# Decoder layer on one core: first out-projection block by seven products, low-row products of three blocks first, last down weights by column halves

**Profiler page.** How to read it: one execution, slowest core, us unless ns; L and a number is a source line. 1 busy time by engine, 2 the same in 40 slices (tenths; PEclk the granted TensorE clock), 3 DMA queues, 4 the chain that set the end, 5 groups by cost and what they waited for, 6 DMA issues and landing times.

```text
span 1467.2 us, 16603 instructions
## 1 busy us (share of the span) xinstructions
PE 1237.6 (84%) x6978; PEld 693.4 (47%) x6978; DVE 381.6 (26%) x799; ACT 234.2 (16%) x539; POOL 15.1 (1%) x78
## 2 busy tenths in 40 slices
PE   7999999999999999658879977858868587776965
PEld 6889886766648854113234423314233142322421
DVE  3096420074585441110111111110111102011114
ACT  2101120144620122101011111001010011100112
POOL 1000000000001000000000000000000000000000
PEclk9999999999999999778979999989989798898988
DMA  9855464344337489999999999999999999999995
GB/s 310 235 172 172 135 210 133 99 114 115 78 124 230 172 340 415 428 428 427 426 428 428 407 427 428 427 427 427 427 427 428 428 427 428 427 428 427 427 427 229
DMA packets 108267, 480.29 MB, mean 327 GB/s; under 512 B 16460, under 2 KB 82208, under 8 KB 82720
## 3 DMA queue, kind: packets, MB, share of 16 engines
q1 hardware_dynamic: 99824, 477.58, 82.3%
q10 hardware_dynamic: 8368, 1.62, 0.7%
HBM read 477.09 MB, written 2.10 MB: 327 GB/s over the span
## 4 chain that ended last, share of the span: by engine, by line
PE 55%; DMA 42%; DVE 2%; ACT 1%; issue 1%; DVEq 0%; SPq 0%; ACTq 0%
DMA ring<-in_expert_w_up_dram 36%; PE PS L969 13%; PE PS L1247 10%; PE PS L1092 5%; DMA spare<-in_expert_w_up_dram 5%; PE PS L958 4%; PE PS L1234 4%; PE PS L992 3%; PE PS L1069 2%; PE PS L1363 2%; PE PS L1225 2%; PE PS L1298 1%; PE PS L1044 1%; PE PS L1281 1%; PE PS L802 1%; PE PS L1373 1%
## 5 line engine op out<-in xcount | busy, mean ns | idle before, releaser
L1247 PE MATMUL PS<-ring,XG 128*32 128x512 f32 x1312 | 233.1, 764 | 136.4 <-DMA ring<-in_expert_w_up_dram 116.0
L1247 PEld LDWEIGHTS PS<-ring,XG 128*32 128x32 f32 x1312 | 57.2, 135 | 265.1 <-issue 261.6
L969 PE MATMUL PS<-hT,ring 128*128 128x256 f32 x704 | 153.0, 379 | 0.0
L969 PEld LDWEIGHTS PS<-hT,ring 128*128 128x128 f32 x704 | 133.6, 190 | 18.5 <-issue 0.5
L2422 DVE TENSOR_TENSOR x<-PS,x 128x1024 f32<-128x1024 f32 x48 | 58.6, 1224 | 225.6 <-PE PS L1298 224.4
L1234 PE MATMUL PS<-ring,XG 128*64 128x512 f32 x192 | 91.4, 633 | 20.7 <-DMA ring<-in_expert_w_up_dram 17.1
L2581 DVE TENSOR_TENSOR hTe<-PS,sg 128x128 f32<-128x128 f32 (+1 forms) x31 | 9.9, 319 | 356.1 <-ACT sg L1905 355.9
L1247 PE MATMUL PS<-spare,XG 128*32 128x512 f32 x208 | 68.1, 814 | 35.6 <-DMA ring<-in_expert_w_up_dram 35.6
L1893 ACT ACTIVATE Hs<-PS 128x512 f32<-128x512 f32 x31 | 18.5, 597 | 495.9 <-PE PS L1247 371.6
L1298 PE MATMUL PS<-Y,SW 128*128 128x512 f32 (+2 forms) x176 | 89.0, 617 | 0.0
L1236 PE MATMUL PS<-ring,XG 128*64 128x512 f32 x176 | 86.4, 648 | 0.0
(11 more groups left out here) (408 smaller groups left out, 1274.9 us busy)
## 6 DMA issues: line engine op xcount, KB each, us to landing
ring<-in_expert_w_up_dram SPq DMA_DIRECT2D x55, 2048.0 KB, 23.0
ring<-in_expert_w_gate_dram SPq DMA_DIRECT2D x54, 2048.0 KB, 26.8
ring<-in_expert_w_down_dram SPq DMA_DIRECT2D x53, 2048.0 KB, 26.1
ring<-in_w_in_dram SPq DMA_DIRECT2D x21, 2048.0 KB, 9.6
spare<-in_expert_w_down_dram SPq DMA_DIRECT2D x10, 2048.0 KB, 27.2
spare<-in_expert_w_gate_dram SPq DMA_DIRECT2D x9, 2048.0 KB, 26.5
spare<-in_expert_w_up_dram SPq DMA_DIRECT2D x9, 2048.0 KB, 22.7
ring<-in_w_out_dram SPq DMA_DIRECT2D x32, 256.0 KB, 7.1
```

Source lines behind the costliest of these rows:

```text
L969: mm = pe.matmul(dst, lhs, rhs, start=(k == 0), stop=(k == DK - 1))
L1247: mm = pe.matmul(PS[r:r + 32, 0, :], XG[:, part, 4 * c + j, column:column + 32], weight_rows(slots[u], 4 * (c % 2) + j), start=(c == 0 and ...
```

**Starting point.**

| what | value |
|---|---|
| time, median of 3 | 1469.86 us |
| profiled execution: its own time | 1469.09 us |
| profiled execution: span | 1467.2 us |
| PE busy | 1237.6 us (84%) |
| DVE busy | 381.6 us (26%) |
| ACT busy | 234.2 us (16%) |
| mean granted PE clock | 0.929 |
| HBM read | 477.09 MB |
| HBM rate from 587 us to 1430 us (40 slices of 36.7 us) | 407 to 428 GB/s |
| chain that ended last | PE 55%, DMA 42%, DVE 2% |

**Reference program.**

```python
    # end of hybrid_mixer: attention heads (1024), mLSTM (512), conv (512) side by side
    return jnp.concatenate([a_out, hm, c], axis=-1) @ w_out          # (256 x 2048) @ (2048 x 2048)
...
    h = rmsnorm(x, ffn_norm_g[l])
    # hier_moe: 32 experts, each token goes to 2; per expert (2048 x 512), (2048 x 512), (512 x 2048)
    hb = jax.nn.silu(xb @ w_gate[e]) * (xb @ w_up[e])
    return (hb @ w_down[e]) * wt[:, None].astype(xb.dtype)
...
    return rmsnorm(x, final_norm_g)
```

**Patch.** Block 0 of the out-projection is computed by the same seven products as the other blocks. The products have an explicit order: `low_rows` of blocks 0, 1 and 2 first, then the rest of block 0, then the rest of 1, the rest of 2, and all of 3. The four `out_part` calls are gone, two of which stood between attention steps. Products of a block wait for the mix sums and their block's weight sums; loads that waited for `out_done` wait for the last product of block 0. At the end, the last expert's down weights are loaded by halves of the output columns instead of halves of the hidden rows, the second in two pieces, and each half's result is copied, scattered and added by itself, with the final norm spread over both engines.

```diff
+PRODUCT_ORDER = [(m, "low_rows") for m in range(3)]
+PRODUCT_ORDER += [(0, name) for name in ("t1", "high_rows", "t4", "t2", "t3", "s4")]
+PRODUCT_ORDER += [(m, name) for m in (1, 2) for name in PRODUCTS[1:]] + [(3, name) for name in PRODUCTS]
+FIRST_BANK = [0, 1, 3, 7]
+def through(m, *names):
+    return max(PRODUCT_ORDER.index((m, name)) for name in names) + 1
...
@@ loads
-                    sp.wait_ge(out_done, TT)
+                    sp.wait_ge(prod_done, through(0, *PRODUCTS))
...
-                sp.wait_ge(prod_done, 7 if c < 3 else 14)
+                sp.wait_ge(prod_done, through(1 if c < 3 else 2, *PRODUCTS))
...
-                for c in range(CHUNKS):
+                for c in range(4 if n == E - 1 else CHUNKS):
                     load_chunk(bass.ds(e, 1), n, c)
+                if n == E - 1:
+                    for half in range(2):
+                        load_last_down(bass.ds(e, 1), half)
...
@@ TensorE
-            out_part(0, conv_f, True, False)
             mean_square(1)
             attend(2, 0)
-            out_part(1, conv_f, True, False)
             attend(3, 0)
             mlstm_columns()
             mean_square(2)
             pe.wait_ge(hm_out, ML_H)
-            out_part(0, ml_f + head_f, False, True)
+            product(0, "low_rows")
             mean_square(3)
-            out_part(1, ml_f + head_f, False, True)
+            product(1, "low_rows")
+            pe.wait_ge(hm_ready, 2 * ML_H)
+            product(2, "low_rows")
...
-            pe.wait_ge(attn_out, HPG * len(STEPS))
+            product(0, "t1")
+            product(0, "high_rows")
+            product(0, "t4")
+            product(0, "t2")
+            product(0, "t3")
+            product(0, "s4")
             for m in (1, 2, 3):
-                product(m, "low_rows")
+                if m == 3:
+                    product(m, "low_rows")
                 product(m, "high_rows")
...
@@ TensorE, last expert
+                hidden_turn_last().then_inc(h_turned_e, 1)
+                last_sum_ahead(0)
+                pe.wait_ge(hid_ready, s + 1)
+                down_last(0, chunk_here(s, 4), (0, 2)).then_inc(w_used[4], 1)
+                last_sum_ahead(1)
...
+                    scatter_last(t, 0).then_inc(sc_filled, 1)
+                slot = chunk_here(s, 5)
+                down_last(1, slot, (0,))
+                pe.wait_ge(last_loaded, 16)
+                down_last(1, slot, (2,)).then_inc(w_used[5], 1)
+                pe.wait_ge(y_saved_a, NV + 1)
+                pe.wait_ge(y_saved_d, NV + 1)
+                scatter_last(0, 1).then_inc(last_filled, 1)
+                pe.wait_ge(sc_added, NG - 2)
+                scatter_last(1, 1).then_inc(sc_filled, 1)
...
-                    if s == NV - 1 and c == 4:
-                        mm.then_inc(w_used[c], 1)
-                        keep_warm(3, 2)
...
@@ VectorE
             dve.tensor_tensor(mix_s1, mix_21, mix_22, ALU.add).then_inc(mix_summed, 1)
-            weights_summed(1)
+            weights_summed(0)
             head_norm(3)
             dve.wait_ge(attn_out, HPG * len(STEPS))
-            dve.wait_ge(out_done, 1)
...
-            for v in range(TT):
-                t = OUT_ORDER[v][1]
-                dve.wait_ge(out_done, v + 1)
-                dve.tensor_tensor(x1[:, t, 0:512], PS[:, v, :], x1[:, t, 0:512], ALU.add).then_inc(out_added, 1)
-                dve.wait_ge(out_added, v + 1)
-                normed(0, t)
-
-            for m in (1, 2, 3):
+            for m in range(4):
...
@@ VectorE, end
+            dve.wait_ge(fing_loaded, 16)
+            add_scattered(NG - 3)
+            add_scattered(NG - 2)
+            last_result(1)
+            last_gain(0)
+            last_gain(1)
+            dve.tensor_scalar(st[:, 10:12], ssq[:, :, 0], 1.0 / D, EPS, ALU.mult, ALU.add).then_inc(fin_sum, 1)
+            add_scattered(NG - 1)
+            final_rstd(0)
+            final(0, PS[:, 0:2, :].rearrange("p a b -> p (a b)"))
+            dve.wait_ge(last_gained, 1)
+            dve.tensor_scalar(x1[:, 0, 0:1024], x1[:, 0, 0:1024], st[:, 14:15], None, ALU.mult).then_inc(fin_ready, 1)
+            final_rstd(1)
+            dve.wait_ge(sc_added, NG)
+            final(1, x1[:, 1, 1024:2048])
```

More of the change, by code:

```diff
@@ L106 @@
 ADDS = [(s, *g) for s in range(NV) for g in scatters_at(s)]
-ADDS += [(NV, (len(QUADS) - 1) % 2, t, cols) for t in range(TT) for cols in range(2)]
-EARLY = len(ADDS) - 4
-ADDS[EARLY:EARLY] = [(NV - 1, (len(QUADS) - 1) % 2, t, cols) for t in range(TT) for cols in (1, 0)]
+EARLY = len(ADDS)
+ADDS += [(NV - 1, (len(QUADS) - 1) % 2, t, cols) for t in range(TT) for cols in (1, 0)]
+ADDS += [(NV, (len(QUADS) - 1) % 2, t, 0) for t in range(TT)] + [(NV, (len(QUADS) - 1) % 2, 1, 1)]
 ADDS_AT = [[n for n, g in enumerate(ADDS) if g[0] == s] for s in range(NV + 1)]
@@ L531, in build @@
         fin_ready = sem("fin_ready")
+        fin_scaled = sem("fin_scaled")
+        last_loaded = sem("last_loaded")
+        last_filled = sem("last_filled")
+        last_gained = sem("last_gained")
         stored = sem("stored")
@@ L545, in build @@
         down_v = expert_w_down[0].rearrange("e (c p j) n -> e c p (j n)", c=2, j=2)
+        down_halves_v = expert_w_down[0].rearrange("e (p j) (h n) -> e h p j n", j=4, h=2)
         def whole(slot):
@@ L616, in load_chunk, with load_last_down @@
                     sp.dma_start(dst, src).then_inc(e_loaded[SLOT_OF[g]], 16)
+            def load_last_down(e, half):
+                g = CHUNKS * (E - 1) + 4 + half
+                m, d = divmod(held_by(g), CHUNKS)
+                sp.wait_ge(w_used[d], m + 1)
+                src = down_halves_v[e, half].rearrange("e p j n -> (e p) j n")
+                dst = whole(SLOT_OF[g]).rearrange("p (j n) -> p j n", j=4)
+                if half == 0:
+                    sp.dma_start(dst, src).then_inc(e_loaded[SLOT_OF[g]], 16)
+                    return
+                sp.dma_start(dst[:, 0:2, :], src[:, 0:2, :]).then_inc(e_loaded[SLOT_OF[g]], 16)
+                sp.dma_start(dst[:, 2:4, :], src[:, 2:4, :]).then_inc(last_loaded, 16)
             last_use = {n % RING: units_through(n) for n in range(len(SLABS))}
@@ L635, in _ @@
             for c in range(1, CHUNKS - 1):
-                sp.wait_ge(prod_done, 7 if c < 3 else 14)
+                sp.wait_ge(prod_done, through(1 if c < 3 else 2, *PRODUCTS))
                 load_chunk(E - STATIC, 0, c)
-            sp.wait_ge(prod_done, 18)
+            sp.wait_ge(prod_done, through(3, "low_rows", "high_rows", "t4"))
             load_chunk(E - STATIC + 1, 1, 0)
-            sp.wait_ge(prod_done, 20)
+            sp.wait_ge(prod_done, through(3, "t2", "t3"))
             load_chunk(E - STATIC, 0, 0)
-            sp.wait_ge(prod_done, 21)
+            sp.wait_ge(prod_done, len(PRODUCT_ORDER))
             load_chunk(E - STATIC, 0, CHUNKS - 1)
@@ L672, in _ @@
                 e = sp.value_load(order_i[0:1, n:n + 1], min_val=0, max_val=E - 1)
-                for c in range(CHUNKS):
+                for c in range(4 if n == E - 1 else CHUNKS):
                     load_chunk(bass.ds(e, 1), n, c)
+                if n == E - 1:
+                    for half in range(2):
+                        load_last_down(bass.ds(e, 1), half)
             sp.wait_ge(w_used[2], 2)
             sp.dma_start(fin_g[:, :], final_norm_g.partition_broadcast(P)).then_inc(fing_loaded, 16)
[L679 to L683, removed]
+            for t, half, made, n in ((0, 1, fin_ready, 1), (0, 0, fin_ready, 2), (1, 0, fin_scaled, 1), (1, 1, fin_ready, 3)):
+                sp.wait_ge(made, n)
+                sp.dma_start(out[0, t * P:(t + 1) * P, 1024 * half:1024 * (half + 1)],
+                             x1[:, t, 1024 * half:1024 * (half + 1)]).then_inc(stored, 16)
             sp.wait_ge(stored, 16 * 2 * TT)
@@ L734, in _ @@
             pool.memset(m_in[:, :, 0:ML_TAPS - 1], 0.0).then_inc(consts_ready, 1)
-            pool.wait_ge(out_done, TT)
+            pool.wait_ge(prod_done, through(0, *PRODUCTS))
             step(pool.memset(lg_t, 0.0))
@@ L1060, in mean_square @@
                 pe.matmul(PS[:, 6 + s % 2, :], av_hd[:, :], osq, start=True, stop=True).then_inc(oms_done, 1)
[L1062 to L1072, removed]
             def product(m, name, ks=range(8)):
@@ L1084, in product @@
                         pe.wait_ge(w_loaded[a], out_at[m])
-                    if n % 2 == 0 and m > 1:
-                        pe.wait_ge(part_added, 4 * (m - 2) + n // 2 + 1)
+                    elif n % 2 == 0 and m:
+                        pe.wait_ge(part_added, 4 * (m - 1) + n // 2 + 1)
+                    if name == "high_rows":
+                        pe.wait_ge(attn_out, HPG * len(STEPS))
                     if name in ("t1", "t2", "t3", "s4"):
@@ L1089, in product @@
                     if name in ("t1", "t2", "t3", "t4"):
-                        pe.wait_ge(w_summed, 4 * (m - 1) + {"t3": 1, "t1": 2, "t2": 3, "t4": 4}[name])
```

(161 more changed lines are left out.)

9 lines of the change are left out of this document (1 added, 8 removed).

**Outcome.** The edit cost 1.0% of the run time.

The kernel with the change takes 1484.39 us (median of 5 runs, 1483.65 to 1486.62), the one before 1469.86 us (5 runs): the ratio is 1.0102, 95% interval [1.0091, 1.0112], so it is slower by 14.5 us. The profiled execution took 1484.39 us, its span is 1482.6 us.

What follows compares the result with a forecast made beforehand. TensorE was taken as full where the change acts first, VectorE close behind. Out-projection losses of 2 + 6.4 + 6 = 14.5 us, less 4.6 us in the tail, made about 10 us slower: 1480 us, range 1472 to 1485.

Steps and rivals of the forecast that it cites:

- the 14.5 us forecast for the out-projection alone: Out-projection: 2 us of longer product work, 6.4 us of waits in block 0, 6 us in blocks 1 and 2.
- The product work: Block 0: seven products cost 24.2 us after about 415.2, against 20.7 us after 416.8; the projection ends 2 us later.
- The wait in block 0: Block 0: VectorE's sums and head norm 3 hold t4 until about 439.8 us; TensorE waits 6.4 us in all.
- The waits in blocks 1 and 2: VectorE's chain of 13 to 13.6 us is covered by only 10.4 us of products: 3 us wait in each block.
- Nothing absorbs the delay: Expert loads wait for block 0's products; from 560 us the stream runs at 428 GB/s, so the delay stays.
- The tail: Kernel's end, by column halves: the last multiply ends near 1459.4 us instead of 1464.0, 4.6 us less.

Runs made afterwards that it cites:

- the later waits filled: The whole change, with two matmuls of 128x504 on unused data put into TensorE's waits before t4 of blocks 1 and 2: 1483.5 us, ratio 1.0090.

**Why the prediction was right on the direction and short on the size.**

The forecast was 1480 us (range 1472 to 1485), 10 us slower, as 14.5 us lost in the out-projection less 4.6 us won at the end. The time measured is 1484.39 us, 14.5 us slower, at the upper end of the range. That this equals the 14.5 us forecast for the out-projection alone is chance: there the loss was about 16.5 us.

**The main cause** of the outcome is that TensorE waits for VectorE's weight sums, and for a head norm queued behind them, in the out-projection. With every operation of the change kept, and only VectorE's weight sums placed earlier in its own order, the time went from 1484.39 to 1473.24 us, and the stage from block 0's start to the ranking of the router from 129.4 to 117.4 us (111.7 before the change). The out-projection part alone gave 1486.02 us (1469.56 before, measured beside it), the tail alone 1469.26 (1470.26 before): the loss is all in the first.

**The product work** (forecast: 2 us longer, 24.2 us in one piece after about 415.2 against 20.7 after 416.8). The seven products are 24.2 us, 3.5 more than what stood there before. Against this stands what is gained ahead of them, where two groups of plain matmuls between the attention steps are gone; the forecast had 1.6 us. From the mean-square matmuls at 397.16 us to block 0 it took 19.6 us before and 18.3 us with the change, 1.3 less; in traces of other kernels with the new products it took 18.0 to 19.6 us, so the gain was 0.1 to 1.7 us. (What stands ahead of those matmuls shifted by up to 1.9 us from trace to trace, whatever the kernel.) This term was near: 2.2 us in the trace of the change. With VectorE's sums made earlier, so that TensorE no longer waits for them, the stage is 5.7 us longer than before: 3.5 us of work; 1.3 us in which TensorE, ahead of transposing a piece of the residual in block 2, waits for adds that VectorE now makes after its sums; a wait of 0.3 us; the rest unassigned.

**The wait in block 0** (forecast: t4 starts at 439.8 us). It started at 439.61. High_rows waited 2.60 us for the last head norm, t4 1.12 us for the fourth weight sum, and high_rows itself was slow; the end of VectorE's chain set the start either way. VectorE's weight sums took 2284 to 2293 ns each here. By the Trainium skill, "VectorE: DVE Perf Modes", section "The perf-mode tier table (the rule you actually need)", a float32 tensor_tensor of 2048 elements has only the basic mode, at 2293 ns. By that rule, with whose time this trace agrees, no layout of these sums would make them cheaper, and placing them is what is left.

**The waits in blocks 1 and 2** (forecast: 3 us each). From the start of high_rows to the start of t4 block 1 took 9.92 us and block 2 9.91, where two products without a wait take 6.9: 3.0 us each. Right. That the two products moved forward took their cover away is shown by a run in which each block's seven products stood together again: these waits vanish, those of block 0 grow to 6.3 and 2.8 us, and the time stays (1484.31 us).

**A slow product** was not forecast: t4 of block 1 took 5.41 us in place of 3.6, with a granted clock of 0.68 over its stretch, after TensorE had idled 2.1 us. That is 1.8 us of the 16.5 by which the first expert load came later. The trace of the out-projection part alone did not have it, and there the router's ranking still came 16.1 us later than before. A wait of 0.5 us for the last add of block 3, which the kernel before does not have, was not in the forecast either.

**Nothing absorbs the delay** (forecast). Right: ranking to the last expert's copy took 914.5 us before and 914.4 after, with 426 to 430 GB/s in most slices between.

**The tail** (forecast: 4.6 us less) is the step that failed in size. Measured: 1.0 us less in the trace of the change, 0.9 in that of the tail alone, whose time did not differ from the kernel before by more than noise (0.9997 [0.9988, 1.0006]). The part that the forecast followed is there: from the end of the last scattering to the end of the last multiply it takes 5.0 us, where it took 9.9. Two things took the rest. First, TensorE's own chain ahead of that got 2.1 us longer (13.2 us from the copy of the last expert's gate and up sums to the end of the last scattering, 11.1 before): turning the hidden values takes 2.08 us instead of 1.16, and between the two halves of the down product (1.92 us each, as before) there now stand two pieces, a matmul group of 1.12 us that puts the residual into PSUM and the scattering of the first half, 1.99 us, where only 1.96 us of warming stood. So the last multiply ends 2.7 us earlier relative to that copy, not 4.6. Then 1.7 us are lost behind the last multiply, with the stores, as told below.

So the sum missed by 3.6 us in the tail and 1.8 in the slow product. The trace's span grew by 15.4 us (16.4 - 1.0); the medians of several runs differ by 14.5.

**What to carry to other kernels.**

Seven products for eight trade matmuls for sums on another engine. Before adding them, follow that engine's chain through the stage, product by product: here it was only 26% busy over the kernel, but ended right before the product that needed it. Work that is moved forward to fill a wait has to come from where it covered nothing; otherwise the wait only moves. And a matmul that runs in an engine's idle gap gives nothing back when you take it away: 28 us of plain matmuls stood against 24.2 us of products, but 3.7 of them filled a gap in which nothing else could run, and taking out the other group of 3.7 between the attention steps gave back 0.1 to 1.7 us.

**What the runs showed of the hardware that I had not expected.**

**Stores that come together land late.** Before, the four stores, a quarter of the output each, were issued from 1459.7 to 1464.0 us and took 2.6 to 2.7 us each to land. After, they were issued from 1475.6 to 1477.9 us and took 2.7 to 4.3 us (median 3.4). The tail's change alone gave the same times as the whole (2.7 to 4.3 us), the out-projection part alone a median of 2.7 us as before. Behind the last multiply the DMA engines are full, windows of the kernel after (window; length; busy time of PE, PEld, DVE, ACT, POOL; granted clock, DMA share, GB/s):

```profile
1477.70:1479.00 1.30, 0.00 (x0) 0.00 (x0) 0.00 (x0) 0.00 (x0) 0.00 (x0) 0.50 1.01 403
1479.00:1481.00 2.00, 0.00 (x0) 0.00 (x0) 0.00 (x0) 0.00 (x0) 0.00 (x0) 0.50 1.01 404
```

In the kernel before they are as full there (406 GB/s from 1464 to 1466 us), but of the 2.1 MB of output about 0.9 MB is still to be stored at that point, and 1.6 MB in the kernel after (worked out from the GB/s of the windows ahead). Finishing more of it at once moved part of what VectorE had gained into the stores: the end came 4.9 us after the last multiply in place of 3.2.

**The same short wait slows the next product at one time and not at another.** The granted clock around the two slow products and a third, after the same wait, that was not slow, in the kernel after:

```profile
433.00:438.60 5.60, 5.41 (x16) 4.14 (x16) 5.53 (x6) 0.00 (x0) 0.00 (x0) 0.70 0.00 0
463.40:468.80 5.40, 5.36 (x17) 4.44 (x18) 1.60 (x3) 0.00 (x0) 3.54 (x32) 0.68 1.13 213
488.90:492.50 3.60, 3.54 (x16) 3.15 (x17) 1.62 (x3) 0.00 (x0) 0.00 (x0) 1.00 0.52 223
```

TensorE had stood idle for 2.6, 2.1 and 2.1 us before them. A mean of 0.70 or 0.68 is a stretch with both levels in it, 1.2 GHz for some six tenths of it and 2.4 GHz for the rest (0.6 x 0.5 + 0.4 = 0.70). With the out-projection part alone, high_rows and t4 of block 0 and t4 of block 1 followed waits of 2.59, 2.80 and 2.09 us, and all three took 3.72 us. The attention steps show it too: where the change took filler matmuls away, TensorE idled 3.43 us, and the granted clock from 397 to 404 us was 0.57 in the kernel after, 0.76 with the out-projection part alone and 1.00 with the later waits filled, which changes nothing ahead of that point. What decides between the two was not found; a run with two extra matmuls in the waits of blocks 1 and 2 took 1483.5 us, within the noise of the change, and did not settle it.
